# Normalising behind the products, and one projection stage, in a two-layer decoder step

### What is the reference?

```python
def rms_norm(x, w):
    return x * rsqrt(mean(x * x, -1) + EPS) * w

def layer_0(x):                       # then layer_1 (gated short convolution) and a last norm
    proj = rms_norm(x, norm_w[0]) @ w_in     # T = 2056 tokens, 1024 inputs, 4104 columns
    sb_q, sb_k, sb_v, sb_z, g_qkv, g_z, g_b, g_a = split(proj)
    o_a = stick_breaking_attention(sb_q, sb_k, sb_v) * silu(sb_z)   # sample: 64 pages of K and V too
    g_q, g_k, g_v = split(silu(causal_conv(g_qkv)))
    o_b = gated_delta_rule(l2norm(g_q) * 128**-0.5, l2norm(g_k), g_v, g_b, g_a)
    o_b = rms_norm(o_b) * silu(g_z)
    return x + concat(o_a, o_b) @ w_out
```

### What was edited?

- Rows stage: x is multiplied by the norm's weight alone and split at once, chunk by chunk of 128 inputs. The factor of each token (Ln, Exp of the mean square) is computed beside the products and applied when a product leaves PSUM, per partition; the same factors are also kept as rows for the next stage. There are two x buffers instead of four, and the first weight block of the next stage is loaded and split here.
- Both projections become one stage of 28 blocks. Every product leaves PSUM on VectorE, multiplied by the token's factor. Short blocks stand between the long ones, and four gate blocks come last. Splitting of weights is on ScalarE and VectorE. The norm of k goes by groups of 412 tokens, two in flight.
- The value products of the pages go by quarters: 32 rows by 256 columns, instead of 64 rows by 512, two for each of the former ones, which leaves out the halves that belong to other heads.
- The constants of the attention stage are loaded in that stage.

```diff
@@ rows stage @@
-def norm_and_rows(nc, name, src, w_dram, w_rows_dram, const_dram, xh, xl, consts, dst, stored):
...
+def rows_and_split(nc, name, src, w_dram, w_rows_dram, xh, xl, rstd, raw, dst, stored, next_w):
+    NX, NB, NRAW = 2, 4, 4
...
+            def load_x(n):
+                if n >= NX:
+                    sp.wait_ge(split_off, (n - NX + 1) * KC)
+                    sp.wait_ge(squared, n - NX + 1)
+                sp.dma_start(x[:, n % NX, :, 0:widths[n]], by_chunk(src)[:, :, groups[n]]).then_inc(x_in[n % NX], 16)
...
+            load_x(0)
+            sp.dma_start(w[:], w_dram).then_inc(w_in, 16)
+            for c in range(4):
+                load_weights(c)
+            load_x(1)
+            for c in range(4, KC):
+                load_weights(c)
+            for j in range(NJ):
+                if j + 2 < NG:
+                    load_x(j + 2)
+                if j == 2:
+                    for c in range(KC):
+                        sp.wait_ge(*is_split(c))
+                    for n in range(2):
+                        next_w.load(sp, n)
+                t0, skip = chunks[j]
+                sp.wait_ge(act_out, j + 1)
+                sp.wait_ge(dve_out, j + 1)
+                sp.dma_start(dst[t0 + skip:t0 + P], out[skip:, j % 2]).then_inc(stored[j % 2], 16)
...
+            def square(n):
+                if n >= 1:
+                    act.wait_ge(reduced, n)
+                nc.scalar.activation(sq[:, :, 0:widths[n]], x[:, n % NX, :, 0:widths[n]], ACT.Square).then_inc(squared, 1)
...
+            def round_x(n):
+                act.wait_ge(x_in[n % NX], n // NX * 16 + 16)
+                for c in range(KC):
+                    nc.scalar.activation(xh[:, c, groups[n]], x[:, n % NX, c, 0:widths[n]], ACT.Copy, scale=w[:, c:c + 1]
+                                         ).then_inc(rounded, 1)
+            def factors(j):
+                act.wait_ge(summed, min(j, NG - 1) + 1)
+                f = factor[:, j:j + 1]
+                nc.scalar.activation(f, st_[:, j % 2, 0:1], ACT.Ln, bias=eps[:, 0:1]).then_inc(logged, 1)
+                act.wait_ge(logged, j + 1)
+                nc.scalar.activation(f, f, ACT.Exp, scale=-0.5).then_inc(factor_set, 1)
...
+            act.wait_ge(w_in, 16)
+            round_x(0)
+            round_weights(0)
+            round_weights(1)
+            square(0)
+            round_weights(2)
+            round_weights(3)
+            round_x(1)
+            for c in range(4, KC):
+                round_weights(c)
+            square(1)
+            for j in range(NJ):
+                if j + 2 < NG:
+                    round_x(j + 2)
+                    square(j + 2)
+                factors(j)
+                o, i = out_ready(act, j, 0)
+                act.wait_ge(factor_set, j + 1)
+                nc.scalar.activation(o, i, ACT.Copy, scale=factor[:, j:j + 1]).then_inc(act_out, 1)
+                if j < NG and j == batches[batch_of[j]][-1]:
+                    row(batch_of[j])
+                if j == NG - 4:
+                    next_w.round(act, 0)
+            act.wait_ge(row_set, len(batches))
...
+            def sums(n):
+                pe.wait_ge(reduced, n + 1)
+                b = batch_of[n]
+                at = groups[n].start - groups[batches[b][0]].start
+                if b >= 2 and n == batches[b][0]:
+                    pe.wait_ge(row_logs, b - 1)
+                pe.matmul(ss[:, b % 2, at:at + widths[n]], mean[:], total[:, n % 2, 0:widths[n]], start=True, stop=True,
+                          skip_group_check=True).then_inc(row_summed, 1)
+                if n >= 2:
+                    pe.wait_ge(logged, n - 1)
+                mm = pe.matmul(st_[:, n % 2, 0:1], total[:, n % 2, 0:P], mean[:, 0:1], start=True, stop=True)
+                if n == NG - 1:
+                    pe.wait_ge(logged, n)
+                    mm = pe.matmul(st_[:, (n + 1) % 2, 0:1], total[:, n % 2, TS:], mean[:, 0:1], start=True, stop=True)
+                mm.then_inc(summed, 1)
+            for j in range(NJ):
+                toks = slice(chunks[j][0], chunks[j][0] + P)
+                for half in range(2):
+                    k = j * 2 + half
+                    if k >= NB:
+                        pe.wait_ge(dve_out if half else act_out, (k - NB) // 2 + 1)
+                    o, cols = acc[:, k % NB, 0:H], slice(half * H, (half + 1) * H)
+                    for c in range(KC):
+                        if half == 0:
+                            pe.wait_ge(split_off, min(j * KC + c + 1, NG * KC))
+                        if k == 0:
+                            pe.wait_ge(*is_split(c))
+                        pe.matmul(o, xh[:, c, toks], hi[:, c, cols], start=(c == 0), stop=False)
+                        pe.matmul(o, xl[:, c, toks], hi[:, c, cols], start=False, stop=False)
+                        mm = pe.matmul(o, xh[:, c, toks], lo[:, c, cols], start=False, stop=(c == KC - 1))
+                    mm.then_inc(product, 1)
+                if j < NG:
+                    sums(j)
...
+            def subtract_x(n):
+                for c in range(KC):
+                    dve.wait_ge(rounded, n * KC + c + 1)
+                    dve.scalar_tensor_tensor(xl[:, c, groups[n]], x[:, n % NX, c, 0:widths[n]], w[:, c:c + 1],
+                                             xh[:, c, groups[n]].bitcast(F32), ALU.mult, ALU.subtract).then_inc(split_off, 1)
             dve.wait_ge(w_in, 16)
...
+            subtract_x(0)
+            subtract_weights(dve, 0)
+            subtract_weights(dve, 2)
+            subtract_x(1)
+            subtract_weights(dve, 4)
+            subtract_weights(dve, 6)
+            for j in range(NJ):
+                if j + 2 < NG:
+                    subtract_x(j + 2)
+                o, i = out_ready(dve, j, 1)
+                dve.wait_ge(factor_set, j + 1)
+                dve.tensor_scalar(o, i, factor[:, j:j + 1], None, ALU.mult).then_inc(dve_out, 1)
+                if j == NG - 4:
+                    next_w.subtract(dve, 0)
...
@@ projection stage @@
-def project_gdn(nc, name, w_dram, par_dram, xh, xl, kv_dst, q_dst, tail_dram, tail_stored):
+def project(nc, name, blocks, par_dram, xh, xl, rstd, w, tail_dram, tail_stored):
...
+    NBLK, NB, NS, AHEAD = len(blocks), 6, 4, 3
...
             def sums(n):
...
+                for m, g in enumerate(parts(n)):
                     k = sums_before[n] + m
+                    pe.wait_ge(squared, k + 1)
                     if k >= 2:
                         pe.wait_ge(logs, k - 1)
...
+                    pe.matmul(ss[:, k % 2, 0:g.stop - g.start], ones[:], sq[:, k % 2, 0:g.stop - g.start],
                               start=True, stop=True).then_inc(summed, 1)
...
+            for n in range(NBLK):
                 pe.wait_ge(w.ready, n + 1)
                 for k in range(first_item[n], first_item[n + 1]):
                     if k >= NB:
                         pe.wait_ge(copied, k - NB + 1)
                     g = items[k][1]
                     w.product(pe, acc[:, k % NB, 0:g.stop - g.start], n, xh, xl, g).then_inc(product, 1)
...
+                if n - 2 in normed:
+                    sums(n - 2)
...
+            def square(n, m):
+                k, g = sums_before[n] + m, parts(n)[m]
+                y, _, _ = buffer(n)
+                if k >= 2:
+                    act.wait_ge(summed, k - 1)
+                nc.scalar.activation(sq[:, k % 2, 0:g.stop - g.start], y[:, g], ACT.Square).then_inc(squared, 1)
             def roots(n):
...
+                for m, g in enumerate(parts(n)):
                     k = sums_before[n] + m
+                    r = root[:, k % 2, 0:g.stop - g.start]
                     act.wait_ge(summed, k + 1)
...
+                    if k >= 2:
+                        act.wait_ge(scaled, k - 1)
+                    nc.scalar.activation(r, ss[:, k % 2, 0:g.stop - g.start], ACT.Ln, bias=eps[:, 0:1]).then_inc(logs, 1)
+                    if m + 2 < len(parts(n)):
+                        square(n, m + 2)
+                    act.wait_ge(logs, k + 1)
+                    nc.scalar.activation(r, r, ACT.Exp, scale=-0.5).then_inc(root_set, 1)
+            for n in range(1, AHEAD):
                 w.round(act, n)
...
+            for n in range(NBLK):
+                if n + AHEAD < NBLK:
+                    w.round(act, n + AHEAD)
+                if n - 2 in normed:
+                    roots(n - 2)
+                if n in silu:
+                    y, _, _ = buffer(n)
+                    if n in conv:
+                        act.wait_ge(convolved, nth(conv, n))
+                    else:
+                        act.wait_ge(copied, first_item[n + 1])
+                    nc.scalar.activation(y, y, ACT.Silu).then_inc(activated, 1)
+                if n in normed:
+                    act.wait_ge(activated, nth(silu, n))
+                    for m in range(min(2, len(parts(n)))):
+                        square(n, m)
...
```

(166 more changed lines are left out.)

265 lines of the change are left out of this document (71 added, 194 removed).

### What did one profiled run look like?

One profiled execution on the slowest core, in us unless ns is written; L12 is line 12 of the kernel. 1 busy time (PEld: TensorE's weight loads), 2 busy tenths in 40 slices (PEclk: granted clock), 3 DMA queues, 4 the chain that ended last, 5 costly groups with the idle time before them and its releaser, 6 DMA issues. The chain is left out here.

```text
span 1275.9 us, 18595 instructions; the slowest of 8 cores (1232.6 to 1275.9 us)
## 1 busy us (share of the span) xinstructions
PE 1060.9 (83%) x7001; PEld 909.1 (71%) x7001; DVE 602.2 (47%) x1291; ACT 525.0 (41%) x1027; POOL 202.6 (16%) x221
## 2 busy tenths in 40 slices
PE   0999799987999999099999378767897987789996
PEld 0999799977898989065555166525665676689996
DVE  4876111122655455357777523562332343447663
ACT  4433101131555444357777334323343434344443
POOL 3442000002221110010000222135642100000000
PEclk9999899998999999679999779867898997789998
DMA  6342212352021210580000377466466422434541
GB/s 157 93 125 93 84 50 75 104 157 84 21 101 62 79 67 5 157 210 1 10 1 1 89 207 184 139 185 173 130 189 242 124 51 103 144 116 163 171 164 36
DMA packets 125740, 138.60 MB, mean 109 GB/s; under 512 B 44166, under 2 KB 102082, under 8 KB 124114
## 3 DMA queue, kind: packets, MB, share of 16 engines
q1 hardware_dynamic: 112480, 93.11, 25.3%
q0 software_dynamic: 9216, 33.56, 7.5%
q10 hardware_dynamic: 3954, 10.74, 2.4%
HBM read 112.84 MB, written 24.53 MB: 108 GB/s over the span
## 5 line engine op out<-in xcount | busy, mean ns | idle before, releaser
L273 PE MATMUL projg_acc<-xh,projg_w_hi 128*128 128x412 f32 (+2 forms) x352 | 123.7, 351 | 11.1 <-POOL projg_w_lo L316 11.1
L274 PE MATMUL projg_acc<-xl,projg_w_hi 128*128 128x412 f32 (+2 forms) x352 | 122.0, 347 | 0.0
L275 PE MATMUL projg_acc<-xh,projg_w_lo 128*128 128x412 f32 (+2 forms) x352 | 121.9, 346 | 0.0
L273 PE MATMUL proj_acc<-xh,proj_w_hi 128*128 128x412 f32 (+2 forms) x256 | 84.9, 332 | 11.7 <-DVE proj_w_lo L316 11.7
L316 POOL TENSOR_TENSOR projg_w_lo<-projg_w_raw,projg_w_hi 128x1024 fp32r<-128x1024 f32 x12 | 37.9, 3163 | 321.2 <-ACT projg_w_hi L312 321.2
L275 PE MATMUL proj_acc<-xh,proj_w_lo 128*128 128x412 f32 (+2 forms) x256 | 84.6, 331 | 0.0
L274 PE MATMUL proj_acc<-xl,proj_w_hi 128*128 128x412 f32 (+2 forms) x256 | 84.5, 330 | 0.0
L736 PE MATMUL pattn_z<-pattn_sp,consts 128*128 128x264 f32 (+2 forms) x272 | 76.9, 400 | 4.4 <-DVE pattn_sp L857 4.4
L237 PE MATMUL rows_acc<-rows_hi,xh 128*128 128x260 f32 x272 | 79.1, 291 | 0.4 <-DVE rows_lo L250 0.4
L239 PE MATMUL rows_acc<-rows_lo,xh 128*128 128x260 f32 x272 | 77.7, 286 | 0.0
L238 PE MATMUL rows_acc<-rows_hi,xl 128*128 128x260 f32 x272 | 77.3, 284 | 0.0
(11 more groups left out here) (330 smaller groups left out, 2660.0 us busy)
## 6 DMA issues: line engine op xcount, KB each, us to landing
buf<-in_w_finish SPq DMA_DIRECT2D x48, 512.0 KB, 3.8
tmp_gdn_kv<-projg_y ACTq DMA_DIRECT2D x8, 1028.0 KB, 5.8
proj_w_raw<-in_w_proj SPq DMA_DIRECT2D x16, 512.0 KB
gdn_kv<-tmp_gdn_kv SPq DMA_DIRECT2D x16, 512.0 KB
rows_x<-in_x SPq DMA_DIRECT2D x15, 512.0 KB, 4.6
projg_w_raw<-in_w_gdn SPq DMA_DIRECT2D x12, 512.0 KB
out_vb<-rows_out SPq DMA_DIRECT2D x16, 260.0 KB, 4.8
out_k<-proj_out SPq DMA_DIRECT2D x4, 1028.0 KB, 4.8
```

The source lines that it names most:

```text
L273: pe.matmul(out, w_hi(c), x_hi(c), start=(n == 0), stop=False)
L274: pe.matmul(out, w_hi(c), x_lo(c), start=False, stop=False)
L275: mm = pe.matmul(out, w_lo(c), x_hi(c), start=False, stop=(n == KC - 1))
```

### How long did it take before?

| | |
|---|---|
| median of 3 runs | 1280.9 us (1266.98 to 1294.74) |
| profiled execution | 1277.65 us; span of its slowest core 1275.9 us, mean granted clock 0.918 |
| PE, DVE, ACT, POOL busy | 83%, 47%, 41%, 16% of the span |
| first row product | 33.66 us |
| last copy-out of the row stage | 141.21 us |
| first attention score | 542.2 us |
| load of one x chunk | 512.0 KB, 4.6 us to landing |
| square of one x chunk (ACT, L191) | 1064 ns |

### What was expected?

TensorE was taken to set the pace up to the first attention matmul. The terms +20 -25 +30 -10 -9 gave +6 us, and with some taken off for better overlap the forecast was 1276 us, range 1240 to 1308.

### What happened to the run time?

The edit cost 3.1% of the run time.

The changed kernel takes 1316.21 us (median of 4 runs, 1307.6 to 1318.01) against 1278.9 us for the kernel before in the same comparison: ratio 1.0314, 95% interval 1.0258 to 1.0369. It is slower. In some executions the cores of one die show a lower granted clock and take longer: the ratios leave these out, the medians in us do not, and the profile of the kernel with the load issued earlier is such a one (cores 4 to 7), so that its whole spans are not compared. The span of the slowest core went from 1275.9 to 1313.3 us, its mean granted clock from 0.918 to 0.900.

A forecast was written before the change was run, and what follows sets the result against it.

The forecast's parts named there:

- First products at about 15 us instead of 33.7, and, with a gap that goes ahead of the projections, 25 us off their start: Row stage: early start and the missing gap before the projections take about 25 us off the projections' start.
- A loop of 9.5 us a chunk, +45 us: Row stage: with two x buffers each chunk pays a loop of 9.5 us against 5.7, over 13 chunks about +45 us.
- A table load at each change between Ln and Exp, +30 us: Projections, k norm: each switch loads a table of 1283 ns; TensorE waits about 8 us for each of four heads, +30 us.
- Waits that go away inside the two projections, -25 us: Projections: the two weight waits, 11.7 and 11.1 us, vanish, worth about 25 us with clock recovery included.
- Short blocks last, -10 us ahead of attention: End of the projections: ending on short blocks takes about 10 us off the 29.3 us before attention.
- Value products by quarters, -9 us: Attention pages: value products take 19.4 us against 36.8; half of the 17 us should show, -9 us.
- The rounding down: Whole kernel: some taken off the +6 us sum for table loads and a loop that may overlap better, giving 1276 us.
- The named way to a slower end: Row stage: loop period of 11 us and waits halving the clock behind them, 1315 us; slower by over 2% had 0.23.

### Why was the prediction wrong?

The forecast was 1276 us, within a range of 1240 to 1308; the kernel took 1316.2 us, 3.1% more than before. The main cause is the order of loads and stores in the row stage. The load of x chunk j+3 stands behind the wait for the copy-out of chunk j, and ScalarE copies chunk j out after it has split chunk j+2, so load, split, square, copy-out and store form a loop of 9.9 us on average where the products of a chunk took 5.7. With the load issued ahead of that wait, and nothing else changed, the row products took 114.2 us instead of 158.4 and the ratio to the kernel before fell from 1.031 to 1.006. The second cause is 40 table loads between Ln and Exp in the projections: with one table for both, the projections took 364.5 us instead of 390.7 and the ratio was 1.010. With both mended the kernel took 1244.3 us, 2.3% less than before.

Step by step, in medians over the cores:

- **First products at about 15 us instead of 33.7, and, with a gap that goes ahead of the projections, 25 us off their start.** The start was right and a little better, 11.2 us; the gain was too large. With the loop taken out, the projections started about 18 us sooner than before: the products that start early then wait 15 to 16 us for their weights to be split.
- **A loop of 9.5 us a chunk, +45 us.** Right, turn by turn. The loop took 9.9 us on average, and taking it out moved the start of the projections by 45 us. Net, the projections started 26.7 us later and not 20, and the difference is the early start, not the loop. (13 chunks of 3.8 us are 49 us, not 45; 12 turns were measured.)
- **A table load at each change between Ln and Exp, +30 us.** Right for this stage: its removal gave back 26.2 us. 48 loads of 1283 ns served these two functions, and with one table 8 do.
- **Waits that go away inside the two projections, -25 us.** This is the step that failed. The 11.7 us at the first projection contain 8.9 us that lie ahead of its first product, and those were already counted in its later start. On core 0 TensorE waited inside 2.8 + 11.1 us and 6.2 us at the norm sums, 20.1 us in all; in the new stage it waits 39.3 us, and not all of that is the table loads. With them gone 18.3 us of waits stayed (on the slowest core of that kernel), 2 us less than before, and the stage still took 364.5 us against 359.4. Of the 18.3, 7.8 us are a wait that I had not looked for: the last short blocks take about 3 us each on TensorE, and the sums of the last q block come up in the queue before VectorE and ScalarE have convolved, activated and squared it. TensorE's busy time in the stage also rose, from 337.0 us to 346.1 with the tables mended; 4.2 of these 9.1 us are ten products of the norm's sums that before came behind the last projection product, the rest is not explained. The gain of one merged stage was nil, not 25 us.
- **Short blocks last, -10 us ahead of attention.** The stretch fell from 34.4 to 20.0 us, 14.4 us, more than forecast; but not all of it is a gain. On core 0 the stretch fell by 12.7 us: 7.3 are the wait (29.3 to 22.0), and 5.5 are sums, with a wait of 1.3 among them, that now lie inside the projections. The constants of attention are also loaded at another time, and no run takes this apart from the order of the blocks.
- **Value products by quarters, -9 us.** Not seen. TensorE's time for them fell from 33.8 to 18.9 us in two kernels that otherwise differ only in the constants that go with them, but the stretch of attention, delta rule and pages took 540.0 us with halves and 542.3 with quarters, where the cores of one kernel differ by 30. The products were priced by their own busy time alone: with quarters the granted clock from the first to the last of them was 0.85 to 0.88 instead of 0.89 to 0.92, and TensorE's whole busy time fell by 8.7 us and not by 14.9.
- **The rounding down.** The sum was +6 us, 1287 from the 1280.9 of the kernel before, and the forecast then took 11 us off for a better overlap, without a row for it.

Measured in medians of stages, the terms are +26.7 +31.3 -14.4 +3.3 = +46.9 us (the median core's span rose by 43.3, the kernel's time by 37.3), where the forecast had +20 +5 -10 -9. 26 us of the 41 between them lie in the projections, where the failed step missed by 30 us and the table loads cost 4 us less than forecast; about 12 us lie in the stretch with the value products, 7 us ahead of the projections. The named way to a slower end, 1315 us by a loop of 11 us with the clock halved behind it, met the number by luck: the loop was 9.9 us and the row stage's granted clock 0.88.

In the kernel before, each of the 8 norms of the projections had one load ahead of its Ln and one ahead of its Exp, 8 and 8, which is what priced the alternation. In the row stages of both kernels Ln and Exp ran without a load between them. The Trainium skill, page "ScalarE: Activation LUTs", section "Table sets: the hidden batching unit", says that one set, natural_log_exp_and_others, holds both functions, so that Ln followed by Exp needs one load. The row stages agree, and so do the projections once that set is asked for: 16 loads in the stage in place of 56. Left to the automatic placement the same pairs took two loads each in the projections; why there and not in the row stage is not shown.

The Trainium skill, the same page, section "What ACT_TABLE_LOAD costs", has about 1283 ns for the load and a further drain of about 1380 ns per switch. The trace agrees with the first figure, and does not show the second: a square ends at 228.46 us, the load starts at 228.47 and its Exp at 229.76, 1.29 us later. An estimate by that page's sum would make the 40 extra loads worth 106 us of ScalarE's time; by the trace they are 51 us.

### What carries over to other kernels?

Where an engine's or a queue's program holds both loads and stores, write down what stands between one load and the next: if a store's wait stands there and its producer needs a later load, the stage runs at the loop's latency. With two buffers, moving the load one place up cost nothing here and was enough; more buffers with the old order were not tried. Before Ln and Exp are set to alternate, see in the trace of that very stage whether each switch loads a table; another stage of the same kernel may have no loads. When a gap is counted as gained, mark on which side of the stage's first product it lies, so that it enters the sum once, and when work is made to start earlier, look at what its next input waits for; and take a change of an engine's busy time for a gain only where that engine is the one that the stretch waits for.

### What did the runs show of the hardware that was not expected?

A gap of a few us costs TensorE more than itself. In the 16 us around a k block's sums it was idle for half the time, the granted clock was 0.71 to 0.75, and a pair of sum products that took 0.96 us took 1.74 us after two gaps of 2.16 and 3.25 us, near the ratio of its two levels (2.4 and 1.2 GHz). With one table for Ln and Exp the gaps were 2.16, 0.41 and 0.40 us, each pair took 0.95 to 0.96 us, and the granted clock of the 16 us around them was 1.00; around two other k blocks' sums it was 0.89. So in the first block the one longer gap cost no more than itself. In the row stage, with 30.1 us of gaps, the granted clock was 0.88 from 31 to 169 us; with the loads reordered it was 1.00.

The stretch of attention, delta rule and pages differs by some 35 us between the cores of one profiled run (519.5 to 554.9 before, 513.2 to 548.5 after). The medians of all six kernels lie between 535.5 and 542.3 us, although the value products took TensorE 15 us less in some of them. In the pair of kernels that differ only in these products and their constants, the granted clock from the first to the last value product was 0.89 to 0.92 with halves and 0.85 to 0.88 with quarters, and TensorE's busy time fell by 8.7 us instead of 14.9. One profiled run of each shows it.
